# Second feed-forward block by Strassen's scheme, with its activations kept in DRAM between up and down

**Profile.** How to read it: one execution, slowest core, us unless ns; L and a number is a source line. 1 busy time by engine, 2 the same in 40 slices (tenths; PEclk the granted TensorE clock), 3 DMA queues, 4 the chain that set the end, 5 groups by cost and what they waited for, 6 DMA issues and landing times. The chain is left out here.

```text
span 3288.5 us, 40636 instructions
## 1 busy us (share of the span) xinstructions
PE 2941.8 (89%) x15957; PEld 2527.7 (77%) x15957; DVE 1851.1 (56%) x2924; ACT 1028.3 (31%) x1466; POOL 908.9 (28%) x301
## 2 busy tenths in 40 slices
PE   4989998799999999979677578889989899999996
PEld 3888996788888888867566566788779688888885
DVE  7627765555555455572689878854336533333336
ACT  5424443232221222231456445633222111111111
POOL 1213331112333233341123512211121233323333
PEclk9989997799999999989788879999999999999998
DMA  6732323411111111101314222231001111111111
GB/s 226 265 103 71 84 64 132 160 34 52 52 39 64 38 51 38 70 21 63 90 61 136 85 66 53 63 116 44 27 20 71 65 52 50 39 51 51 51 51 51
DMA packets 112339, 240.06 MB, mean 73 GB/s; under 512 B 53524, under 2 KB 72471, under 8 KB 99015
## 3 DMA queue, kind: packets, MB, share of 16 engines
q1 hardware_dynamic: 107175, 220.70, 20.6%
q10 hardware_dynamic: 4320, 14.29, 1.3%
q0 software_dynamic: 704, 3.15, 0.3%
HBM read 202.58 MB, written 38.67 MB: 73 GB/s over the span
## 5 line engine op out<-in xcount | busy, mean ns | idle before, releaser
L1081 PE MATMUL psum<-h_hi,w_hl 128*128 128x512 f32 x2432 | 751.6, 390 | 16.8 <-DVE ffn_relu L1658 12.8
L1070 POOL TENSOR_TENSOR w_hl<-w_raw,w_hl 128x2048 fp32r<-128x2048 f32 x65 | 324.0, 4984 | 862.9 <-ACT w_hl L1064 862.9
L1081 PEld LDWEIGHTS psum<-h_hi,w_hl 128*128 128x128 f32 x2432 | 456.9, 188 | 113.7 <-issue 18.4
L1098 PE MATMUL psum<-w_hl,ffn_a_hi 128*128 128x512 f32 x1600 | 494.3, 390 | 6.5 <-DVE residual L1421 6.5
L1081 PE MATMUL psum<-h_lo,w_hl 128*128 128x512 f32 x1216 | 473.9, 390 | 0.0
L451 PE MATMUL psum<-w_hl,h_hi 128*128 128x256 f32 (+1 forms) x1920 | 355.8, 288 | 29.6 <-POOL w_hl L414 15.2
L1098 PEld LDWEIGHTS psum<-w_hl,ffn_a_hi 128*128 128x128 f32 x1600 | 301.4, 188 | 69.5 <-DVE residual L1421 6.9
L414 POOL TENSOR_TENSOR w_hl<-w_raw,w_hl 128x2048 fp32r<-128x2048 f32 (+2 forms) x40 | 184.8, 4622 | 565.5 <-ACT w_hl L406 565.5
L1064 ACT ACTIVATE w_hl<-w_raw 128x2048 fp32r<-128x2048 f32 x65 | 124.6, 1916 | 692.3 <-PE psum L1098 355.0
L451 PEld LDWEIGHTS psum<-w_hl,h_hi 128*128 128x128 f32 x1920 | 307.1, 197 | 31.3 <-POOL w_hl L414 15.8
L1098 PE MATMUL psum<-w_hl,ffn_a_lo 128*128 128x512 f32 x800 | 311.9, 390 | 0.0
(11 more groups left out here) (387 smaller groups left out, 5073.3 us busy)
## 6 DMA issues: line engine op xcount, KB each, us to landing
w_raw<-in_w_up SPq DMA_DIRECT2D x38, 1024.0 KB, 4.7
w_raw<-in_w_down SPq DMA_DIRECT2D x27, 1024.0 KB, 5.0
ada_w<-in_w_ada ACTq DMA_DIRECT2D x26, 512.0 KB, 4.7
w_raw<-in_w_in_T SPq DMA_DIRECT2D x12, 1024.0 KB, 6.8
ada_w<-in_w_ada SPq DMA_DIRECT2D x22, 512.0 KB, 5.2
w_raw<-in_xa_wkv SPq DMA_DIRECT2D x8, 1024.0 KB, 5.4
w_raw<-in_w_in_G SPq DMA_DIRECT2D x8, 648.0 KB, 5.0
p1G<-sb_stage SPq DMA_DIRECT2D x16, 324.0 KB, 3.5
```

The costliest lines, as they stand in the source:

```text
L1070: pool.tensor_tensor(self.k.w_lo[s][:, :], self.k.w_raw[s][:, :], self.k.w_hi[s][:, :].bitcast(F), ALU.subtract).then_inc(self.k.wsem["w_r ...
L1081: m = pe.matmul(k.bank[b][:, :], w[:, t * CW + f * P:t * CW + (f + 1) * P], h[:, t, half * 512:half * 512 + 512], start=t == 0 and w is w_ ...
L1098: m = pe.matmul(k.bank[4 + out % 4][:, :], a[f][:, tile * P:(tile + 1) * P], w[:, f * D + half * 512:f * D + half * 512 + 512], start=f == ...
```

**Starting point.**

| what | value |
|---|---|
| time, median of 3 runs | 3290.83 us (3290.61 to 3293.72) |
| span of the profiled execution | 3288.5 us |
| PE busy, whole span | 2941.8 us (89%) |
| DVE busy, whole span | 1851.1 us (56%) |
| ACT busy, whole span | 1028.3 us (31%) |
| POOL busy, whole span | 908.9 us (28%) |
| HBM, mean over the span | 73 GB/s |

**Computes.**

```python
    f = jnp.square(jax.nn.relu(x @ w_up[l] + b_up[l])) @ w_down[l] + b_down[l]
    x = layer_norm(DN_ALPHA * x + f, ln3_g[l], ln3_b[l])
```

**Patch.** The product up of groups 3 to 15 and the whole product down are done by Strassen's scheme in Winograd's form: each is cut into quarters, and seven products of quarters take the place of eight, with fifteen sums of quarters. Groups 0 to 2 are plain, while the sums of the activations (`s1`, `s2`, `s4`, and one in place) are made on VectorE. The up banks alternate between 0 to 3 and 4 to 7 from group to group; the relu and squares move to ScalarE. Up and down are no longer interleaved. Each group's four squared quarters and the three sums of them are stored in DRAM (`operands`, 1.8 MB a group), and the residual is stored too (`x_kept`, 4 MB), since its place holds sums. When all of up is done, the residual is loaded back and scaled, and 28 products down follow (4 parts of 1024 hidden columns by 7), each in four banks of 128 tokens by 512 columns and in two halves of 24 matmuls; their operands are loaded from DRAM and split into high and low parts as they come, and the results are added to one or two places each, in the residual or in an accumulator. Loops over groups are unrolled. The diff, cut to its core:

```diff
+UP_ORDER = (1, 6, 5, 7, 2, 3, 4)
+DOWN_ORDER = (6, 1, 2, 5, 3, 7, 4)
+U2, V, W, C22, C11, C12, C21 = range(1, 8)
+LEFT, RIGHT = slice(0, 512), slice(512, 1024)
+X11, X12, X21, X22 = (0, LEFT), (0, RIGHT), (4, LEFT), (4, RIGHT)
+PLACES = {6: (None,), 1: (None, X11), 2: (X11,), 5: (X12, X22), 3: (X12,), 7: (X22, X21), 4: (X21,)}
+OPERAND_AT = {1: 0, 2: 1, 4: 2, 7: 3, 5: 4, 6: 5, 3: 6}
...
+    J, Q = G // 4, 7 * (G // 4)
...
+        def up_operand(g, p):
+            s = g % 2
+            return {1: weight(s, 0, 0), 2: weight(s, 1, 0), 3: weight(s, 1, 1), 7: weight(s, 0, 1),
...
+
+        nth = lambda g, p: 7 * (g - PLAIN) + UP_ORDER.index(p)
+        ON_DVE, ON_POOL = (6, 5, 4), (1, 7, 2, 3)
...
+                def keep(g):
+                    sp.wait_ge(squared, g + 1)
+                    sp.dma_start(operands[g, :, 0:3 * H], ro[:, 0:3, :].rearrange("p a n -> p (a n)")).then_inc(kept_a, 16)
+                    sp.wait_ge(a_sums, 4 * g + 4)
+                    sp.dma_start(operands[g, :, 3 * H:7 * H], ro[:, 3:7, :].rearrange("p a n -> p (a n)"))\
+                      .then_inc(kept_s, 16)
...
+                def load_down(pair):
+                    j, h, at = pair // 4, pair % 4 // 2, pair % 2
+                    sp.dma_start(w_down_raw[j % 2][h][:, at, :, :].rearrange("p f n -> p (f n)"), w_down[pair, :, :])\
+                      .then_inc(w_in[j % 2], 16)
+
+                def load_a(u):
+                    q, h = u // 2, u % 2
+                    p, j = product(q)
+                    pair, at = 4 * j + 2 * h, OPERAND_AT[p]
+                    sp.wait_ge(kept_a, 16 * (pair + 2))
+                    sp.wait_ge(kept_s, 16 * (pair + 2))
+                    if u < 4:
+                        sp.wait_ge(prod, nth(G - 1, 7) + 1)
+                    else:
+                        sp.wait_ge(a_lo, u - 3)
+                    sp.dma_start(a_raw[u % 4][:, :, :], operands[pair:pair + 2, :, at * H:(at + 1) * H]
+                                 .rearrange("g p n -> p g n")).then_inc(a_in[u % 4], 16)
...
+                for g in range(PLAIN, G):
+                    split_done(g)
+                    if g + 2 < G:
+                        load_raw(g + 2)
+                    elif g == G - 2:
+                        load_down(0)
+                        sp.wait_ge(s_lo, 4)
+                        load_down(2)
+                        load_down(3)
+                    else:
+                        load_down(1)
+                    keep(g - 1)
+                for u in range(4):
+                    load_a(u)
+                sp.wait_ge(prod, nth(G - 1, 3) + 1)
+                for m in range(4):
+                    sp.dma_start(k.x[:, 2 * m:2 * m + 2, :].rearrange("p a n -> p (a n)"),
+                                 x_kept[:, 2 * m * D:2 * (m + 1) * D]).then_inc(x_back, 16)
+                keep(G - 1)
+                for q in range(Q):
+                    if q % 7 == 0 and q // 7 + 1 < J:
+                        j = q // 7 + 1
+                        if j == 1:
+                            sp.wait_ge(prod, 7 * (G - PLAIN))
+                            sp.wait_ge(kept_a, 16 * G)
+                            sp.wait_ge(kept_s, 16 * G)
+                        else:
+                            sp.wait_ge(td, 8 * (j - 1))
+                            sp.wait_ge(b_lo_pool, 7 * (j - 1))
+                            sp.wait_ge(b_lo_dve, 7 * (j - 1))
+                        for pair in range(4 * j, 4 * j + 4):
+                            load_down(pair)
+                    for u in (2 * q + 4, 2 * q + 5):
+                        if u < 2 * Q:
+                            load_a(u)
+                    if q == Q - 7:
+                        sp.wait_ge(scaled, NT)
+                        sp.dma_start(grow[:, :], rows(gain)).then_inc(rows_in, 16)
+                        sp.wait_ge(td, 8 * (J - 1))
+                        sp.wait_ge(b_lo_pool, 7 * (J - 1))
+                        sp.wait_ge(b_lo_dve, 7 * (J - 1))
+                        sp.dma_start(srow[:, :], rows(shift)).then_inc(rows_in, 16)
                 for i in range(NT):
...
+                def plain(g):
+                    s = g % 2
+                    pe.wait_ge(*wt.at("w_ready", s, g // 2 + 1))
+                    if g == 2:
+                        pe.wait_ge(up_out, 4)
+                    up_products(k, pe, hh, hl, up_mm, s, range(wt.begun if g == 0 else 0, 4), 4 * s)
...
+                def up(g, p):
+                    n, at = nth(g, p), 4 * (g % 2)
+                    if p in ON_POOL:
+                        pe.wait_ge(lo_pool, 4 * (g - PLAIN) + ON_POOL.index(p) + 1)
+                    else:
+                        pe.wait_ge(lo_dve, 3 * (g - PLAIN) + ON_DVE.index(p) + 1)
...
+                    bank = at + {1: 0, 6: 1, 5: 2, 7: 3, 2: 0, 3: 1, 4: 2}[p]
+                    old, here = 7 * (g - 2 - PLAIN), 7 * (g - PLAIN)
+                    if p == 2:
+                        pe.wait_ge(act_out, g - PLAIN + 1)
+                    elif p in (3, 4):
+                        pe.wait_ge(dve_out, here + {3: U2, 4: V}[p])
+                    elif p == 1 and g < PLAIN + 2:
+                        pe.wait_ge(up_out, 4 * (g - 1))
+                    else:
+                        reached(pe, dve_out, old + {1: C11, 6: C12, 5: C21, 7: C22}[p])
+                    w_hi, w_lo = (blocks(slot(n)[:, part, :]) for part in range(2))
+                    h_hi, h_lo = A[p]
+                    for t in range(4):
+                        for m, (w, h) in enumerate(((w_hi, h_hi), (w_lo, h_hi), (w_hi, h_lo))):
+                            mm = pe.matmul(k.bank[bank][:, :], w[:, t, :], h[:, t, :],
+                                           start=t == 0 and m == 0, stop=t == 3 and m == 2)
+                    mm.then_inc(prod, 1)
+                for g in range(PLAIN):
+                    plain(g)
+                for g in range(PLAIN, G):
+                    for p in UP_ORDER:
+                        up(g, p)
+
+                def down(q, h):
+                    p, j = product(q)
+                    u = 2 * q + h
+                    ah, al, bh, bl = halves[u % 4]
+                    pe.wait_ge(a_lo, u + 1)
+                    pe.wait_ge(b_lo_pool if h else b_lo_dve, q + 1)
+                    if q == 0 and h == 0:
+                        pe.wait_ge(dve_out, 7 * (G - 1 - PLAIN))
+                    if q == 1 and h == 0:
+                        pe.wait_ge(dve_out, 7 * (G - PLAIN))
+                    for m in range(4):
+                        if h == 0 and q > 1:
+                            pe.wait_ge(evac, evacuated_whole(q - 2, m))
+                        for a in range(2):
+                            for n, (x_, w) in enumerate(((ah, bh), (ah, bl), (al, bh))):
+                                mm = pe.matmul(k.bank[bank_set(q) + m][:, :], x_[:, a, m * P:(m + 1) * P], w[:, a, :],
+                                               start=h == 0 and a == 0 and n == 0, stop=h == 1 and a == 1 and n == 2)
+                        if h == 1:
+                            mm.then_inc(bank_mm, 1)
+                    if h == 0:
+                        mm.then_inc(half_mm, 1)
+                for q in range(Q):
+                    for h in range(2):
+                        down(q, h)
...
+                def square(g):
...
                     else:
...
+                        act.wait_ge(relued, g - PLAIN + 1)
+                    act.activation(ro[:, 0:4, :], ro[:, 0:4, :], ACT.Square).then_inc(squared, 1)
...
+                def first_sum(g):
+                    act.wait_ge(prod, nth(g, 1) + 1)
+                    if g > PLAIN:
+                        act.wait_ge(dve_out, 7 * (g - 1 - PLAIN) + C11)
+                    act.activation(u1[:, :], k.bank[4 * (g % 2)][:, :], ACT.Copy).then_inc(act_out, 1)
...
+                def half_upper(u):
+                    q, h = u // 2, u % 2
+                    if q < Q:
+                        p, j = product(q)
+                        half_free(act, u)
+                        act.wait_ge(a_in[u % 4], 16 * (u // 4 + 1))
+                        act.activation(halves[u % 4][0][:, :, :], a_raw[u % 4][:, :, :], ACT.Copy).then_inc(a_hi, 1)
+                        if p in (1, 2, 3):
+                            act.wait_ge(w_in[j % 2], 64 * (j // 2 + 1))
+                        else:
+                            act.wait_ge(td, 8 * j + {5: 2 * h + 1, 6: 2 * h + 2, 7: h + 5, 4: h + 7}[p])
+                        act.activation(halves[u % 4][2][:, :, :], down_operand(j, p, h), ACT.Copy).then_inc(b_hi, 1)
...
+                for g in range(PLAIN, G):
+                    upper(g + 1, 1)
+                    if g > PLAIN:
+                        square(g - 1)
+                    first_sum(g)
+                    upper(g + 1, 6)
+                    upper(g + 1, 5)
+                    upper(g + 1, 7)
+                    upper(g + 1, 2)
+                    if g == G - 1:
```

(245 more changed lines are left out.)

231 lines of the change are left out of this document (150 added, 81 removed).

**After the run.** The edit saved 1.7% of the run time.

The changed kernel takes 3234.22 us (median of 4 runs, 3226.45 to 3238.02) against 3290.72 us before. The ratio is 0.9827, with a 95% interval of 0.9809 to 0.9845: 56.5 us, or 1.7%, less. The profiled execution spans 3231.3 us, against 3288.5 us.

The account below looks back on a forecast made before the run. The prediction took the stage to be bound by the number of matmuls on TensorE. Its sum was 3290.8 - 78.8 (matmuls) - 10 (start) + 28 (passage) + 5 (small waits) = 3236 us, range 3212 to 3262.

Parts of the forecast that it names:

- The matmuls: Feed-forward block, bound by matmul count on TensorE: 3072 before, 2724 after; the 348 removed are worth 78.8 us.
- The start: Start of the block: relu on ScalarE and own banks for the second group bring about 10 us back; some waits remain.
- The passage from up to down: Between up and down: late third operand, then eight scalings delaying the next ones; stall and slow restart cost 28 us.
- small waits: Other small waits, place not named: 5 us added.
- how the transfers fill the time: Up to down: residual, operands and w_down precede the third product's operand; at 265 to 350 GB/s it starts 14 to 20 us late.
- VectorE beside TensorE: Added VectorE work hides: 12.3 us in an up group of 19.0, 9.5 us in a down product of 10.9.
- way to a slower time: Products down: VectorE needs over 14 us each, not 10.9, giving back more than 90 us: 3305 us; chance of slower 0.06.
- The end: Tail of the kernel: stays as long, its last four tiles being normalised as before.

**Why the prediction was right.**

The main cause of the outcome: TensorE sets the pace of the feed-forward block, and it has 348 matmuls less to do, 78.8 us at 226.5 ns each. With 348 matmuls put back into the changed kernel, and nothing added on any other engine, it took 3312.9 us in place of 3234.2, 78.7 us more (76.6 by the two traces, 82.6 by the ratios to the kernel before). Of these 78.8 us, waits, slow clock and wider spacing behind the start of the block gave back 29.9, nearly all of it between the products up and the products down, and the start gained 7.9 beside them. The forecast of 3236 us against 3234.2 measured rests on these terms. The terms for the matmuls and the start hold; the one for the passage holds in size, with part of its mechanism wrong.

**The matmuls (forecast -78.8).** The trace before showed TensorE without a pause for 600 us at full clock, so their number was the time. The trace after has exactly 348 fewer (15957 to 15609). That they would cost what they did before holds within 1%: products up stand at 228.2 ns (220 us for 964), products down at 226.4 (240 us for 1060).

**The start (forecast -10).** Measured -7.9. The wait of 12.8 us for relu, which on VectorE stood behind eight scalings of the residual, is gone; 4.8 us of waiting for the low part of the second slot's weights came instead. That such a wait would remain was forecast. In the three other runs with the same start it was 2.5 to 2.6 us, which would make this term the 10 us of the forecast. The forecast read the 12.34 us of the chain as all eight scalings; they are seven of them, and all eight took 13.47 us. Moving relu ahead of the scalings in the kernel before, without Strassen's scheme, gave 9.3 us. This part of the gain is not the scheme's.

**The passage from up to down (forecast +28, and 5 for small waits).** Measured +28.7 in the passage: waits of 2.6, 15.0 and 6.8 us ahead of the first, third and fourth product down, and 4.2 us of slow clock and wider spacing in the products down. No small waits followed; in their place the matmuls of the products up stood a little further apart, 2.4 us in all, and the slow clock at the start cost about 1 us less than before. Forecast were 14 to 20 us ahead of the third product and about 7 for the scalings behind it. Each of the two was tested by taking its cause away. With the third product's operand loaded ahead of the last stores and of the 4 MB of w_down, the waits fell from 24.5 to 9.9 us, the one ahead of the third product was gone, and the time fell to 3218.5 us. With the scalings cut to 8 columns the waits fell to 17.8 us and the one ahead of the fourth product was gone; there the trace shows it, the times alone do not.

**The step that was wrong inside that term: how the transfers fill the time.** The forecast had about 10 MB go without a pause at 265 to 350 GB/s. They go faster and with a pause. Nor does its sum lead to 14 to 20 us: at these rates 10 MB take 29 to 38 us, two products down cover 21.8 of them, and what was added to the 7 to 16 us that are left is not stated. The transfers of 2855 to 2925 us in 40 slices of 1.75 us each:

```profile
DMA  0190009899999999960009349999999988700000
GB/s 0 56 393 0 0 0 426 177 370 406 415 448 435 417 417 426 412 290 14 0 0 449 150 145 431 417 426 421 431 387 409 411 215 238 265 9 0 0 0 0
```

The residual comes back at 370 to 448 GB/s and has landed by about 2887 us. Then the queue is nearly idle, since the issuing engine stands at the stores of the last group: these need its squares on ScalarE and its sums on VectorE, and those sums stand behind the split of the second product's operand. The chain of waits after shows it:

```profile
2877.64 1.93 ACT ffn_ro L1812
...
2885.97 2.81 DVE ffn_ro L1947
2888.81 0.70 DVE ffn_ro L1949
...
2890.98 3.77 DMA ffn_operands<-ffn_ro
2895.20 0.43 SPq L1654
...
2896.85 11.30 DMA ffn_a_raw<-ffn_operands
2908.24 1.06 ACT ffn_half_a_hi L1847
```

Only then is w_down issued, and behind it the operand, which takes 11.30 us where a load of its size takes 3.7 in the median. Too low a rate and a pause left out nearly cancelled; that the sum fits so well is in part luck.

**VectorE beside TensorE (forecast: both stages fit, the second barely).** They fit; TensorE has no wait in either. But VectorE was busy for longer than forecast. A product down takes 226.93 / 240 x 10.9 = 10.3 us of VectorE, not 9.5, and a group up 172.31 / 220 x 19.2 = 15.0, not 12.3. The operations themselves were not dearer: a split of 1024 columns takes 1.22 us alone, where 1.37 was reckoned. What was left out is waiting for GpSimd, which the profile counts as busy: 34.4 us of the 226.93, or 1.6 us per product down (last section). The forecast's way to a slower time, over 14 us of VectorE per product down, needed a third more. Its 3305 us does not follow from its terms either: 90 us on top of 3236 are 3326. That VectorE did not set the pace at 95% busy is shown by the kernel with the matmuls put back: they cost 78.7 us where the count says 78.8, and TensorE was as free of waits in the products down as before.

**The end (forecast: unchanged).** 26.4 us behind the last matmul before, 26.1 after.

**What to carry to other kernels.**

Where one engine never idles in a stage, count its instructions before and after and multiply by their spacing; that gave the main term to within a per cent here, with VectorE busy for up to 95% beside it. Then look for what is lost where two stages that used to be interleaved now follow each other: an issuing engine that waits for the last store of one stage holds up the first loads of the next, and small loads that are needed soon go ahead of big ones that are needed late (14 to 16 us here for moving two loads). Ask which part of a gain comes from a reordering that the old kernel could have had as well. And read a busy share of VectorE with care when GpSimd works beside it: part of it can be waiting.

**What was not expected of the hardware.**

VectorE and GpSimd hold each other up when both read two operands from SBUF. Timeline of the changed kernel in the products down, GpSimd first (start us, us, engine, line):

```profile
3000.58 2.58 POOL L1922 TENSOR_TENSOR ffn_half_b_lo<-ffn_y,ffn_half_b_hi 128x1024 fp32r<-128x1024 f32 x1 [7.76 <-ACT ffn_half_b_hi L1852]
3011.46 3.12 POOL L1922 TENSOR_TENSOR ffn_half_b_lo<-ffn_w_down,ffn_half_b_hi 128x1024 fp32r<-128x1024 f32 x1 [8.30 <-ACT ffn_half_b_hi L1852]
```

```profile
2999.69 1.22 DVE L2010 TENSOR_TENSOR ffn_half_a_lo<-ffn_a_raw,ffn_half_a_hi 128x1024 fp32r<-128x1024 f32 x1
3000.83 3.41 DVE L2014 TENSOR_TENSOR ffn_half_b_lo<-ffn_y,ffn_half_b_hi 128x1024 fp32r<-128x1024 f32 x1
...
3012.25 3.42 DVE L2010 TENSOR_TENSOR ffn_half_a_lo<-ffn_a_raw,ffn_half_a_hi 128x1024 fp32r<-128x1024 f32 x1
```

A VectorE split of this size takes 1.22 us alone and 3.41 us when it starts inside an operation of GpSimd, and it ends 1.1 us after GpSimd has ended (3004.24 against 3003.16, 3015.67 against 3014.58), so it looks as if it had waited for all of it. From 2960 to 3200 us, in 22 products down, 16 VectorE operations take 3.12 to 3.42 us, 34.4 us in all beyond what they take alone, and every one of them overlaps an operation of GpSimd; those of this size that overlap none take 1.23 us at most. The other way round, the GpSimd operation that began at 3011.46, while VectorE was in one of its own, took 3.12 us, where the shortest take 2.39. By the Trainium skill (SBUF — State Buffer, "Who interferes with whom") a VectorE instruction with two SBUF inputs contends with a GpSimd instruction that reads SBUF, and one with at most one SBUF input doesn't, outside the modes that use both ports. The trace agrees: 30 of the 96 evictions into the residual, which read one operand from PSUM, overlap an operation of GpSimd, and none of the 96 takes over 0.69 us. No run here took GpSimd's part away, so these waits are read from the trace and not shown by an experiment.

The transfers of the passage run at 370 to 449 GB/s in most slices between 2870 and 2912 us, and at 419 GB/s in the mean from 2869.4 to 2886.0 us, well above the 265 of the best slice of the page before, which spans 82 us. The Trainium skill (DMA: Bandwidth & Descriptors, "Where 436 GB/s comes from") puts the ceiling of the 16 ports at 435 GB/s, and the mean agrees; single slices of 1.75 us read up to 449. The same section has a transfer between HBM and SBUF bound by about 358 GB/s of HBM. Here, with one core at work, the 419 GB/s lie above it, and the measurement decides.
